# Turning the last two SiLU quarters with 0/1 matmuls between the gate matmuls of a hybrid encoder block

## The chip, the cores and the metric

The kernel runs on the 8 cores of one Trainium2 chip. Each core computes one half of one of four sequences, 2048 positions, and no core waits for another. The metric is device microseconds of the slowest core: 879.0 us, median of three runs (878.77 to 880.67).

## The reference

With z = RMSNorm(h), and p = z @ w_in split in value, gate and S5 input, the block is (cut to what matters here)

```
conv_out = silu(layernorm(depthwise_conv31(v * sigmoid(gate))))      # 512 channels
y        = gelu(bidirectional_ssm(u) + d_skip * u)                   # 512 channels
ssm_out  = y * sigmoid(y @ glu_w + glu_b)
h = h + concat(conv_out, ssm_out) @ w_out
h = h + relu(rmsnorm(h) @ w_ff1)^2 @ w_ff2
out = rmsnorm(h) without the 16 meta positions
```

## The kernel before

The stage in question lies between the recurrence and the feed-forward part, some 337 to 376 us after the start. Each engine runs a program of its own; semaphores tie them together, and all orders are written out by hand. `at("name", i)` is the count that a semaphore has once its i-th event is done.

Two tensors arrive there in a "group" layout: `gs` (the GELU's output) and `sil` (the SiLU's). A partition holds one of 8 time slots and one of 16 channels of a group; 32 groups and 256 time blocks lie along the free axis. The matmuls that follow need channels on the partitions and time along the free axis: `mixs` for the S5 half and `mixc` for the convolution half, each four quarters `c` of 128 channels by 2048 positions. There are two ways from one layout to the other:

- The bounce through DRAM. ScalarE issues one write per quarter (`back_write`, L269), then SyncE issues eight reads per quarter (`back_read`, L1587), one for each group of 16 channels. All four quarters of `sil` go this way (`yc`), and quarters 0 and 1 of `gs` (`ys`).
- `select(c)` (L480 to L497). 64 matmuls with a 0/1 matrix `selm`, each on a 32 by 32 tile of the array, write one quarter into four PSUM banks, and VectorE copies each bank to SBUF as bf16 (L1234). Quarters 2 and 3 of `gs` go this way. The two calls use the banks `SELB`.

Then `glu()` makes the gates: four blocks `b` of 512 positions, each with four output tiles `m` of 4 matmuls (L512). A block takes the four banks `GB[b % 2]`: 4, 5, 2, 3 for even blocks and 0, 1, 6, 7 for odd ones. ScalarE takes the sigmoid of each bank into one of two buffers `gsg` (L825), and VectorE multiplies it into `mixs` (L875). The sigmoid of tile n waits for the product of tile n - 2, and from block 2 on a gate matmul waits for the sigmoid of two blocks before.

`outproj(t)` (L516 to L534) is 16 matmuls for 128 positions: for each half of the 1024 output columns four on `mixs`, then four on `mixc`. Output tile 0 waits for each quarter of `mixc` (`yc_in0` to `yc_in3`). After `outproj(2)` the tiles alternate with the transposes of the next norm (L539), then comes the feed-forward part, 2048 matmuls of 512 columns.

SyncE's queue takes its DMAs in the order of the program: reads of `yc` 0 and 1, two tiles of the residual `h`, reads of `yc` 2 and 3, fourteen more tiles of `h`, then `gfin`. GpSimd waits for all four `yc` before it loads the first chunks of the feed-forward weights (`w1c`, `w2c`), since the second lies over the SiLU's input. `h` lies partly over `sil`: its tiles 12 to 15 of the loading order take `sil`'s place.

Of the kernel before, what the change touches and what calls it, by code (L numbers as in the profile page):

```python
# [9 lines left out]
ALU = mybir.AluOpType  # L10
# [40 lines left out]
def _emit(nc, known):  # L51
# [221 lines left out]
    def tensor_program(T):  # L273
# [206 lines left out]

        def select(c):

            if c == 2:
                T.wait_ge(*at("selm_in"))
                T.wait_ge(*at("ln_mul", 15))
                T.wait_ge(*at("gelu", (5, 1)))
            else:
                T.wait_ge(*at("gelu", (7, 1)))
            for a in range(2):
                for b in range(2):  # L490
                    for x in range(4):
                        for r in range(4):
                            j = (r + x) % 4
                            mm = T.matmul(pb[SELB[c][r]][32 * j:32 * j + 32, 256 * a:256 * a + 256], selm[32 * r:32 * r + 32, 48 * a + 16 - 16 * b:48 * a + 48 - 16 * b],
                                          gs[32 * r:32 * r + 32, 8 * c + 2 * j + b, :], start=b == 0, stop=b == 1,
                                          skip_group_check=True, tile_position=(32 * r, 32 * j))
            mm.then_inc(*sig("sel_mm", c))  # L497

        def glu():

            T.wait_ge(*at("gluw_in"))
            T.wait_ge(*at("ys_in0"))
            T.wait_ge(*at("ys_in1"))
            for b in range(4):
                T.wait_ge(*at("sel_v", (3, b)))
                for m in range(4):
                    if b == 1:
                        T.wait_ge(*at("sel_v", (3, m)))
                    if b >= 2:
                        T.wait_ge(*at("glu_sg", (b - 2, m)))  # L510
                    for k in range(4):
                        mm = T.matmul(pb[GB[b % 2][m]][:], gluw[:, k, m * 128:(m + 1) * 128], mixs[:, k, b * 512:(b + 1) * 512],  # L512
                                      start=(k == 0), stop=(k == 3))
                    mm.then_inc(*sig("glu_mm", (b, m)))

        def outproj(t):  # L516
            if t % 4 == 0:
                T.wait_ge(*at("mixg", (3, t // 4)))
            if t < 3:
                T.wait_ge(*at("glu_sg", ((2, 3), (3, 1), (3, 3))[t]))  # L520
            else:
                T.wait_ge(*at("resid", (t - 3, 1)))
            for half in range(2):
                for k in (4, 5, 6, 7, 0, 1, 2, 3):
                    if t == 0 and half == 0 and k == 4:
                        T.wait_ge(*at("wout_in"))
# [126 lines left out]
    def scalar_program(A):  # L653
# [219 lines left out]
    def vector_program(V):  # L873
# [350 lines left out]
        for i in range(16):  # L1224
# [3 lines left out]
            if i + 4 < 16:  # L1228
                ln_sub(i + 4)

        for c in (2, 3):
            V.wait_ge(*at("sel_mm", c))
            for r in range(4):
                V.tensor_copy(mixs[:, c, 512 * r:512 * r + 512], pb[SELB[c][r]][:]).then_inc(*sig("sel_v", (c, r)))  # L1234
        V.wait_ge(*so_far("sel_v"))
        for b in range(4):
            for m in range(4):
                V.wait_ge(*at("glu_sg", (b, m)))
                if m == 0:
                    V.wait_ge(*at("glu_mm", (b, 3)))  # L1240
                sl = mixs[:, m, b * 512:(b + 1) * 512]
                tt(sl, sl, gsg[m % 2][:], ALU.mult).then_inc(*sig("mixg", (m, b)))

# [134 lines left out]
    def gpsimd_program(G):  # L1378
# [145 lines left out]
    def sync_program(S):  # L1524
# [243 lines left out]
```

## Time and profile before

| | |
|---|---|
| median of 3 runs | 879.0 us |
| the profiled execution | 880.37 us |
| its slowest core | core 4, span 879.1 us |
| spans of all cores | 870.8 to 879.1 us |
| busy: TensorE, VectorE, ScalarE, GpSimd | 767.5, 493.1, 360.6, 396.3 us |

The profiled execution took 1.27 us more than the span of its slowest core, from the first instruction to the last. The page shows that slowest core. Busy shares are means over the whole program; what a change in one stage is worth is read from the waits in that stage.

### The profile page before, as it was taken

To read this page: it belongs to the slowest core of one execution; us is meant where nothing else is said; L and a number is where in the kernel's file an instruction comes from. 1 tells how busy PE (TensorE), PEld (TensorE's weight loads), DVE (VectorE), ACT (ScalarE), POOL (GpSimd) and SP (SyncE) were. 2 spreads that over 40 slices of the span, in tenths; PEclk is the share of its full clock that TensorE was granted. 3 is DMA by queue.
4 is the path that set the end of the run, shared out by engine and by line. 5 is a ranking of instruction groups with operands and counts; after the bars stand their busy time and mean duration, and the time that the engine had idled before them with its cause. 6 is when DMAs were issued, how large, how long until landed. Compare 5 with 4: busy or idle time off the path is not lost.

```text
span 879.1 us, 14794 instructions; the slowest of 8 cores (870.8 to 879.1 us)
## 1 busy us (share of the span) xinstructions
PE 767.5 (87%) x4643; PEld 384.4 (44%) x4712; DVE 493.1 (56%) x938; ACT 360.6 (41%) x592; POOL 396.3 (45%) x432
## 2 busy tenths in 40 slices
PE   0456667688988998799999999999999999999995
PEld 0323334345445585255544444444444444444442
DVE  4846875867888886456443534434243343433576
ACT  4978987633134548466611121111211112111553
POOL 3787894966899643000233333333323233232221
PEclk9988989999999999899999999999999999999998
DMA  8569986782239936892060603306033060230143
GB/s 234 164 185 219 195 162 134 142 107 48 77 87 99 132 96 181 215 257 70 1 97 0 97 1 45 52 1 97 0 42 56 1 96 1 37 61 1 72 168 145
DMA packets 62716, 85.15 MB, mean 97 GB/s; under 512 B 7824, under 2 KB 45840, under 8 KB 62640
## 3 DMA queue, kind: packets, MB, share of 16 engines
q1 hardware_dynamic: 46512, 60.93, 29.8%
q0 software_dynamic: 14544, 19.79, 15.4%
q10 hardware_dynamic: 1584, 3.48, 1.1%
q8 instruction: 40, 0.66, 0.3%
q14 instruction: 36, 0.29, 0.1%
HBM read 85.56 MB, written 18.40 MB: 118 GB/s over the span
## 4 chain that ended last, share of the span: by engine, by line
PE 68%; POOL 11%; issue 8%; ACT 7%; SPq 2%; DVE 2%; DMA 1%; ACTq 0%; POOLq 0%; DVEq 0%
PE p_pb L557 25%; PE p_pb L570 25%; PE p_pb L530 6%; SPq L1587 2%; ACT s_zt L659 2%; PE p_pb L306 2%; PE p_pb L476 2%; POOL s_ct L1380 2%; POOL s_cw L1380 1%; ACT s_wb L687 1%; ACT s_zt L664 1%; PE p_pb L385 1%; PE p_pb L427 1%; POOL s_pst L1305 1%; PE p_pb L437 1%
## 5 line engine op out<-in xcount | busy, mean ns | idle before, releaser
L875 DVE TENSOR_TENSOR s_h<-s_h,p_pb 128x512 f32<-128x512 f32 x280 | 189.8, 686 | 255.0 <-PE p_pb L570 245.2
L1380 POOL TENSOR_TENSOR s_hid<-s_rl 128x512 bf16<-128x512 f32 x128 | 132.3, 1038 | 320.7 <-ACT s_rl L843 320.7
L557 PE MATMUL p_pb<-s_zf,s_w1c 128*128 128x512 bf16 x1002 | 224.9, 379 | 1.2
L570 PE MATMUL p_pb<-s_w2c,s_hid 128*128 128x512 bf16 x1005 | 225.0, 379 | 1.0
L843 ACT ACTIVATE s_rl<-p_pb 128x512 f32<-128x512 f32 x128 | 75.9, 596 | 317.3 <-PE p_pb L557 308.0
L570 PEld LDWEIGHTS p_pb<-s_w2c,s_hid 128*128 128x128 bf16 x1024 | 100.2, 98 | 120.9 <-issue 0.6
L557 PEld LDWEIGHTS p_pb<-s_zf,s_w1c 128*128 128x128 bf16 x1024 | 100.0, 98 | 120.2
L306 PE MATMUL p_pb<-s_zsl,s_winu 128*128 128x512 bf16 x243 | 67.9, 426 | 13.0 <-ACT s_ust L680 10.8
L385 PE MATMUL p_pb<-s_zsl,s_winv 128*128 128x512 bf16 x250 | 55.9, 379 | 5.6 <-DVE s_usc L1083 3.9
L283 PE MATMUL p_pb<-s_ident,s_zt 128*128 128x128 bf16 (+1 forms) x264 | 24.0, 244 | 40.5 <-ACT s_zt L664 39.9
L664 ACT ACTIVATE s_zt<-s_xt,s_ss 128x1024 bf16<-128x1024 f32 (+1 forms) x33 | 38.0, 1153 | 21.2 <-POOL s_ss L1380 21.2
L306 PEld LDWEIGHTS p_pb<-s_zsl,s_winu 128*128 128x128 bf16 x256 | 25.9, 107 | 43.7 <-issue 25.4
L385 PEld LDWEIGHTS p_pb<-s_zsl,s_winv 128*128 128x128 bf16 x256 | 24.6, 98 | 36.2 <-issue 7.7
L283 PEld LDWEIGHTS p_pb<-s_ident,s_zt 128*128 128x128 bf16 (+1 forms) x264 | 18.9, 111 | 48.6 <-issue 48.1
L1380 POOL TENSOR_TENSOR s_cw<-s_ct,s_ct 128x1088 bf16<-128x1088 f32 x16 | 39.9, 2495 | 0.6
L530 PE MATMUL p_pb<-s_wout,s_mixc 128*128 128x512 bf16 x124 | 33.7, 389 | 6.5 <-DMA s_mixc<-scr_yc 6.3
L1380 POOL TENSOR_TENSOR s_ct<-s_pwre,s_cmat 128x1088 f32<-128x1088 f32 x16 | 34.3, 2147 | 2.9 <-ACT s_winu L741 1.5
L659 ACT ACTIVATE s_zt<-s_xt 128x1024 bf16<-128x1024 f32 (+1 forms) x33 | 34.6, 1048 | 1.9 <-PE p_pb L283 1.2
L1380 POOL TENSOR_TENSOR s_ct<-s_pwim,s_cmat 128x1088 f32<-128x1088 f32 x16 | 34.3, 2146 | 0.0
L530 PE MATMUL p_pb<-s_wout,s_mixs 128*128 128x512 bf16 x125 | 33.5, 389 | 0.2
L875 DVE TENSOR_TENSOR s_zf<-p_pb,s_pv 128x1024 bf16<-128x1024 bf16 x16 | 19.6, 1225 | 24.9 <-PE p_pb L539 24.9
L875 DVE TENSOR_TENSOR s_wsr<-p_pb,s_wt 128x512 bf16<-128x512 f32 x32 | 20.7, 681 | 15.2 <-PE p_pb L323 15.2
(201 smaller groups left out, 954.9 us busy)
## 6 DMA issues: line engine op xcount, KB each, us to landing
s_xt<-xl SPq DMA_DIRECT2D x32, 512.0 KB, 7.3
s_h<-xl SPq DMA_DIRECT2D x16, 512.0 KB, 14.2
s_w1c<-w_ff POOLq DMA_DIRECT2D x8, 1024.0 KB, 11.9
s_w2c<-w_ff POOLq DMA_DIRECT2D x8, 1024.0 KB, 11.3
out<-s_h SPq DMA_DIRECT2D x15, 512.0 KB, 2.6
s_wstv<-w_in SPq DMA_DIRECT2D x4, 1024.0 KB, 8.7
s_kf<-scr_rs SPq DMA_DIRECT2D x8, 384.0 KB, 18.9
s_wstu<-w_in SPq DMA_DIRECT2D x4, 512.0 KB, 12.2
```

The lines of the kernel that those rows point to most:

```text
L283: i = T.transpose(pbv[:, k * 128:k * 128 + nr], ZT[n % 2][:nr, k * 128:(k + 1) * 128], ident[:nr, :nr])
L306: mm = T.matmul(pb[i % 2][:], winu[:, k, c * 128:(c + 1) * 128], zrhs(kind, b, k), start=(k == 0), stop=(k == 7))
L385: mm = T.matmul(pb[VGB[v][half]][:, 0:n], winv[:, k, (1 - half) * 512 + c * 128:(1 - half) * 512 + (c + 1) * 128], zrhs(kind, b, k), start ...
L476: mm = T.matmul(byj[:, m], cw[64 * gi:64 * gi + 64, u, ri, e0:e0 + 8, :], st[64 * gi:64 * gi + 64, u, ri, :], start=False, stop=n == 8 and ...
L530: mm = T.matmul(pb[OPB[t % 3][half]][:, :], src[:, k % 4, t * 128:(t + 1) * 128], wout[:, k, half * 512:(half + 1) * 512], start=(k == 4), ...
L557: mm = T.matmul(pb[f][:, :], w1c[fc % 2][:, k, f * 128:(f + 1) * 128], zf[:, k, b * 512:(b + 1) * 512], start=(k == 0), stop=(k == 7))
L570: mm = T.matmul(pb[4 + n % 4][:, :], hid[step % 2][:, f, ti * 128:(ti + 1) * 128], w2c[fc % 2][:, f, half * 512:(half + 1) * 512], start=f ...
L659: A.activation(ZT[n % 2][:nr, :], XT[n % 4][:nr, :], AF.Square, scale=1.0 / 32.0, accum_out=ss[n % 4][:nr, 0:1]).then_inc(*sig("sq", n))
L664: A.activation(ZT[n % 2][:nr, :], XT[n % 4][:nr, :], AF.Identity, scale=ss[n % 4][:nr, 1:2]).then_inc(*sig("z", n))
L843: A.activation(rl[f % 2][:], pb[f][:, :], AF.Relu).then_inc(*sig("relu", (step, f)))
L875: return V.tensor_tensor(o, a, b, op=op)
L1380: return G.tensor_tensor(o, a, b, op=op)
```

## The change

Quarters 2 and 3 of `sil` no longer go through DRAM. `select` now takes its source and its banks, and is called four times. The code of both `glu()` and the calls of `select` is one function that runs: GELU quarters 2 and 3, gate block 0, SiLU quarter 2 into the banks of block 1, gate block 1, SiLU quarter 3 into the banks of block 2, gate blocks 2 and 3. VectorE copies the eight new banks into `mixc`: four ahead of the products of block 0, four between the products of block 1. The writes and reads of `yc` 2 and 3 are gone; SyncE's queue goes on with `h`, and waits for `sil_mm` 3 before tile 12 of it; GpSimd's first weight loads wait for `yc` 0 and 1 and the last SiLU.

```diff
-            for b in range(4):
-                T.wait_ge(*at("sel_v", (3, b)))
-                for m in range(4):
-                    if b == 1:
-                        T.wait_ge(*at("sel_v", (3, m)))
-                    if b >= 2:
-                        T.wait_ge(*at("glu_sg", (b - 2, m)))
-                    for k in range(4):
...
+            T.wait_ge(*at("sel_v", (3, 0)))
+            glu_block(0)
+            T.wait_ge(*at("sel_v", (3, 3)))
+            T.wait_ge(*at("silu", 11))
+            select(sil, GB[1], 2, "sil_mm")
+            T.wait_ge(*at("sil_v", (2, 3)))
+            glu_block(1)
+            T.wait_ge(*at("glu_sg", (0, 3)))
+            T.wait_ge(*at("silu", 15))
+            select(sil, GB[0], 3, "sil_mm")
+            T.wait_ge(*at("sil_v", (3, 3)))
+            glu_block(2)
+            T.wait_ge(*at("glu_sg", (1, 3)))
+            glu_block(3)
...
-                    if t == 0 and half == 0 and k < 4:
+                    if t == 0 and half == 0 and k < 2:
                         T.wait_ge(*at("yc_in%d" % k))
...
-            A.wait_ge(*at("silu", 4 * c + 3))
-            back_write(A, "yc", sil, c, 0, 8)
+            if c < 2:
+                A.wait_ge(*at("silu", 4 * c + 3))
+                back_write(A, "yc", sil, c, 0, 8)
...
+        V.wait_ge(*at("sil_mm", 2))
+        for r in range(4):
+            turned(mixc, GB[1], 2, r, "sil_v")
         V.wait_ge(*so_far("sel_v"))
-        for b in range(4):
+        for m in range(4):
+            gate(0, m)
+        for m in range(4):
+            V.wait_ge(*at("sil_mm", 3))
+            turned(mixc, GB[0], 3, m, "sil_v")
+            gate(1, m)
+        for b in (2, 3):
             for m in range(4):
...
-        G.wait_ge(*at("yc_in2"))
-        G.wait_ge(*at("yc_in3"))
+        G.wait_ge(*at("silu", 15))
...
-        for c in (2, 3):
-            S.wait_ge(*at("ycw%d" % c, 0))
-            back_read("yc", c, c + 1, 0, 8, mixc)
         for t in range(2, 16):
+            if t == 12:
+                S.wait_ge(*at("sil_mm", 3))
             h_load(t)
```

On TensorE, from the last turned GELU quarter to the first output tile, this stands before:

```order
L494 MATMUL p_pb<-s_gs,s_selm 32x256 x63
L512 MATMUL p_pb<-s_mixs,s_gluw 128x512 [waits gluw_in,ys_in0,ys_in1,sel_v]
L512 MATMUL p_pb<-s_mixs,s_gluw 128x512 x15
L512 MATMUL p_pb<-s_mixs,s_gluw 128x512 [waits sel_v]
L512 MATMUL p_pb<-s_mixs,s_gluw 128x512 x3
```

and this after (`sel_v` and `sil_v` are VectorE's copies out of PSUM, `glu_sg` ScalarE's sigmoids):

```order
L487 MATMUL p_pb<-s_gs,s_selm 32x256 x63
L495 MATMUL p_pb<-s_mixs,s_gluw 128x512 [waits gluw_in,ys_in0,ys_in1,sel_v]
L495 MATMUL p_pb<-s_mixs,s_gluw 128x512 x15
L487 MATMUL p_pb<-s_sil,s_selm 32x256 [waits sel_v,silu]
L487 MATMUL p_pb<-s_sil,s_selm 32x256 x63
L495 MATMUL p_pb<-s_mixs,s_gluw 128x512 [waits sil_v]
L495 MATMUL p_pb<-s_mixs,s_gluw 128x512 x15
L487 MATMUL p_pb<-s_sil,s_selm 32x256 [waits glu_sg,silu]
L487 MATMUL p_pb<-s_sil,s_selm 32x256 x63
L495 MATMUL p_pb<-s_mixs,s_gluw 128x512 [waits sil_v]
```

Before, one gate tile followed the other. Now a turned quarter stands ahead of block 1 and of block 2, and each of these blocks waits for the copies of the quarter ahead of it.

On VectorE, from the copies of the last GELU quarter to the products of block 1, this stands before:

```order
L1234 CAST s_mixs<-p_pb 128x512 x3
L875 TENSOR_TENSOR s_mixs<-s_mixs,s_gsg_168 128x512 [waits sel_v,glu_sg,glu_mm]
L875 TENSOR_TENSOR s_mixs<-s_mixs,s_gsg_169 128x512 [waits glu_sg]
L875 TENSOR_TENSOR s_mixs<-s_mixs,s_gsg_168 128x512 [waits glu_sg]
L875 TENSOR_TENSOR s_mixs<-s_mixs,s_gsg_169 128x512 [waits glu_sg]
L875 TENSOR_TENSOR s_mixs<-s_mixs,s_gsg_168 128x512 [waits glu_sg,glu_mm]
```

and this after:

```order
L1240 CAST s_mixc<-p_pb 128x512 [waits sil_mm]
L1240 CAST s_mixc<-p_pb 128x512 x3
L883 TENSOR_TENSOR s_mixs<-s_mixs,s_gsg_168 128x512 [waits sel_v,glu_sg,glu_mm]
L883 TENSOR_TENSOR s_mixs<-s_mixs,s_gsg_169 128x512 [waits glu_sg]
L883 TENSOR_TENSOR s_mixs<-s_mixs,s_gsg_168 128x512 [waits glu_sg]
L883 TENSOR_TENSOR s_mixs<-s_mixs,s_gsg_169 128x512 [waits glu_sg]
L1240 CAST s_mixc<-p_pb 128x512 [waits sil_mm]
L883 TENSOR_TENSOR s_mixs<-s_mixs,s_gsg_168 128x512 [waits glu_sg,glu_mm]
L1240 CAST s_mixc<-p_pb 128x512 [waits sil_mm]
L883 TENSOR_TENSOR s_mixs<-s_mixs,s_gsg_169 128x512 [waits glu_sg]
```

The four copies of SiLU quarter 2 come ahead of the products of block 0, and those of quarter 3 alternate with the products of block 1.

## Rows read from the trace of the kernel before

**Rows 1.** Spans and mean granted TensorE clock of single cores.
```profile
core 2: 877.5 us, clock 0.974
core 3: 870.8 us, clock 0.980
core 4: 879.1 us, clock 0.972
```
**Rows 2.** Timeline of TensorE, core 4 (start us, us, what, idle before, releaser).
```profile
337.08 0.83 PE L494 MATMUL p_pb<-s_gs,s_selm 32*32 32x256 bf16 x64 [0.57 <-ACT s_gs L800]
...
341.46 15.45 PE L512 MATMUL p_pb<-s_mixs,s_gluw 128*128 128x512 bf16 x62 [1.59 <-DVE s_mixs L1234]
356.75 1.03 PE L530 MATMUL p_pb<-s_wout,s_mixs 128*128 128x512 bf16 x4
...
360.53 0.38 PE L530 MATMUL p_pb<-s_wout,s_mixc 128*128 128x512 bf16 x1 [2.33 <-DMA s_mixc<-scr_yc]
364.91 0.58 PE L530 MATMUL p_pb<-s_wout,s_mixc 128*128 128x512 bf16 x1 [4.00 <-DMA s_mixc<-scr_yc]
...
375.81 0.61 PE L539 MATMUL p_pb<-s_ident,s_zt 128*128 128x128 bf16 x8
```
**Rows 3.** Timeline of TensorE, core 3.
```profile
340.21 13.97 PE L512 MATMUL p_pb<-s_mixs,s_gluw 128*128 128x512 bf16 x64 [1.37 <-DVE s_mixs L1234]
...
358.52 0.38 PE L530 MATMUL p_pb<-s_wout,s_mixc 128*128 128x512 bf16 x1 [1.30 <-DMA s_mixc<-scr_yc]
...
367.37 0.61 PE L539 MATMUL p_pb<-s_ident,s_zt 128*128 128x128 bf16 x8
```
**Rows 4.** Timeline of SyncE's queue, core 4.
```profile
347.95 11.94 SPq L1587 DMA_DIRECT2D s_mixc<-scr_yc  x16
359.94 14.75 SPq L1591 DMA_DIRECT2D s_h<-xl  x14
```
**Rows 5.** Timeline of VectorE, core 4.
```profile
338.02 4.88 DVE L1234 CAST s_mixs<-p_pb 128x512 bf16<-128x512 f32 x8 [3.07 <-PE p_pb L494]
347.73 1.29 DVE L875 TENSOR_TENSOR s_mixs<-s_mixs,s_gsg 128x512 bf16<-128x512 bf16 x2 [4.83 <-ACT s_gsg L825]
...
369.02 0.69 DVE L875 TENSOR_TENSOR s_h<-s_h,p_pb 128x512 f32<-128x512 f32 x1 [2.73 <-PE p_pb L530]
```
**Rows 6.** Timeline of VectorE, core 3, then core 2.
```profile
336.98 4.88 DVE L1234 CAST s_mixs<-p_pb 128x512 bf16<-128x512 f32 x8 [3.10 <-PE p_pb L494]
338.53 4.88 DVE L1234 CAST s_mixs<-p_pb 128x512 bf16<-128x512 f32 x8 [3.08 <-PE p_pb L494]
```
**Rows 7.** Timeline of ScalarE, core 4.
```profile
340.20 2.19 ACT L805 ACTIVATE s_sil<-s_yv 128x512 bf16<-128x512 f32 x4
342.90 2.19 ACT L805 ACTIVATE s_sil<-s_yv 128x512 bf16<-128x512 f32 x4 [0.51 <-ACT s_sil L805]
345.57 1.28 ACT L825 ACT_TABLE_LOAD   x1 [0.49 <-ACT s_sil L805]
346.87 1.26 ACT L825 ACTIVATE s_gsg<-p_pb,s_pv 128x512 f32<-128x512 f32 x2
372.98 1.15 ACT L836 ACTIVATE s_zt<-s_h,s_ss 128x1024 bf16<-128x1024 f32 x1 [0.36 <-DVE s_ss L1255]
```
**Rows 8.** Stretches of core 4 (us, busy of five engines, PEclk, DMA share, GB/s).
```profile
342.00:343.00 1.00, 1.00 (x4) 0.43 (x3) 0.89 (x2) 0.49 (x2) 0.00 (x0) 0.50 0.45 75
345.00:346.00 1.00, 1.00 (x6) 0.45 (x5) 0.00 (x0) 0.51 (x2) 0.00 (x0) 0.90 0.69 211
...
368.00:369.00 1.00, 1.00 (x4) 0.30 (x3) 0.00 (x0) 0.00 (x0) 0.00 (x0) 0.50 1.00 283
369.00:370.00 1.00, 1.00 (x6) 0.40 (x5) 0.69 (x1) 0.20 (x1) 0.00 (x0) 0.95 1.00 238
```
**Rows 9.** Timeline of TensorE, core 6.
```profile
360.34 0.51 PE L530 MATMUL p_pb<-s_wout,s_mixc 128*128 128x512 bf16 x1 [3.44 <-DMA s_mixc<-scr_yc]
...
370.87 0.61 PE L539 MATMUL p_pb<-s_ident,s_zt 128*128 128x128 bf16 x8
```

More of the change, by code:

```diff
@@ L215, in _emit @@
     OPB = [(2, 3), (0, 1), (6, 7)]
-    SELB = {2: (4, 5, 2, 3), 3: (0, 1, 6, 7)}
     GB = [(4, 5, 2, 3), (0, 1, 6, 7)]
@@ L479, in ssm_out, with select @@
                                     mm.then_inc(*sig("y_mm", (i, gi)))
[L481 to L488, printed above, removed]
+        def select(src, banks, c, done):
             for a in range(2):
@@ L493, in select, with glu_block, selections_and_gates @@
                             j = (r + x) % 4
-                            mm = T.matmul(pb[SELB[c][r]][32 * j:32 * j + 32, 256 * a:256 * a + 256], selm[32 * r:32 * r + 32, 48 * a + 16 - 16 * b:48 * a + 48 - 16 * b],
-                                          gs[32 * r:32 * r + 32, 8 * c + 2 * j + b, :], start=b == 0, stop=b == 1,
+                            mm = T.matmul(pb[banks[r]][32 * j:32 * j + 32, 256 * a:256 * a + 256], selm[32 * r:32 * r + 32, 48 * a + 16 - 16 * b:48 * a + 48 - 16 * b],
+                                          src[32 * r:32 * r + 32, 8 * c + 2 * j + b, :], start=b == 0, stop=b == 1,
                                           skip_group_check=True, tile_position=(32 * r, 32 * j))
-            mm.then_inc(*sig("sel_mm", c))
-        def glu():
+            mm.then_inc(*sig(done, c))
+        def glu_block(b):
+            for m in range(4):
+                for k in range(4):
+                    mm = T.matmul(pb[GB[b % 2][m]][:], gluw[:, k, m * 128:(m + 1) * 128], mixs[:, k, b * 512:(b + 1) * 512],
+                                  start=(k == 0), stop=(k == 3))
+                mm.then_inc(*sig("glu_mm", (b, m)))
+        def selections_and_gates():
+            T.wait_ge(*at("selm_in"))
+            T.wait_ge(*at("ln_mul", 15))
+            T.wait_ge(*at("gelu", (5, 1)))
+            select(gs, GB[0], 2, "sel_mm")
+            T.wait_ge(*at("gelu", (7, 1)))
+            select(gs, GB[1], 3, "sel_mm")
             T.wait_ge(*at("gluw_in"))
@@ L503, in glu @@
             T.wait_ge(*at("ys_in1"))
-            for b in range(4):
-                T.wait_ge(*at("sel_v", (3, b)))
-                for m in range(4):
-                    if b == 1:
-                        T.wait_ge(*at("sel_v", (3, m)))
-                    if b >= 2:
-                        T.wait_ge(*at("glu_sg", (b - 2, m)))
-                    for k in range(4):
-                        mm = T.matmul(pb[GB[b % 2][m]][:], gluw[:, k, m * 128:(m + 1) * 128], mixs[:, k, b * 512:(b + 1) * 512],
-                                      start=(k == 0), stop=(k == 3))
-                    mm.then_inc(*sig("glu_mm", (b, m)))
+            T.wait_ge(*at("sel_v", (3, 0)))
[12 more added lines that the diff above has]
+            glu_block(3)
         def outproj(t):
@@ L631, in tensor_program @@
             ssm_out(i)
-        select(2)
-        select(3)
-        glu()
+        selections_and_gates()
         outproj(0)
@@ L1229, in vector_program, with turned, gate @@
                 ln_sub(i + 4)
+        def turned(dst, banks, c, r, name):
+            V.tensor_copy(dst[:, c, 512 * r:512 * r + 512], pb[banks[r]][:]).then_inc(*sig(name, (c, r)))
+        def gate(b, m):
+            V.wait_ge(*at("glu_sg", (b, m)))
+            if m == 0:
+                V.wait_ge(*at("glu_mm", (b, 3)))
+            sl = mixs[:, m, b * 512:(b + 1) * 512]
+            tt(sl, sl, gsg[m % 2][:], ALU.mult).then_inc(*sig("mixg", (m, b)))
         for c in (2, 3):
@@ L1233, in vector_program @@
             for r in range(4):
-                V.tensor_copy(mixs[:, c, 512 * r:512 * r + 512], pb[SELB[c][r]][:]).then_inc(*sig("sel_v", (c, r)))
+                turned(mixs, GB[c - 2], c, r, "sel_v")
+        V.wait_ge(*at("sil_mm", 2))
+        for r in range(4):
+            turned(mixc, GB[1], 2, r, "sil_v")
         V.wait_ge(*so_far("sel_v"))
-        for b in range(4):
-            for m in range(4):
[L1238 to L1242, printed above, removed]
+        for m in range(4):
+            gate(0, m)
+        for m in range(4):
+            V.wait_ge(*at("sil_mm", 3))
+            turned(mixc, GB[0], 3, m, "sil_v")
+            gate(1, m)
+        for b in (2, 3):
+            for m in range(4):
+                gate(b, m)
         def resid_add(t):
```

## The prediction

> **What bounds the kernel now.** I read the spans of the cores first: from 870.8 to 879.1 us, with core 4 the last [rows 1]. Next came TensorE's timeline of core 4 through the stage of the change [rows 2]. The gate matmuls run to 356.75 and the output projection starts. Its first tile then stands still twice for DMA: 2.33 us for quarter 2 of `mixc` and 4.00 us for quarter 3, until 364.91. SyncE's queue shows why: the reads of quarters 2 and 3 are issued from 347.95 to 359.89 [rows 4], and the last of them has still to land. The first transposes of the next norm start at 375.81 [rows 2]. From there to the end of the span core 4 takes 879.1 - 375.81 = 503.3 us, and core 3, which gets there at 367.37 [rows 3], takes 870.8 - 367.37 = 503.4 us. So what follows is the same on both, and a core's span is the time of its first transposes plus 503.4. The whole question is when they start.
>
> I therefore count everything from the first of VectorE's eight copies of turned GELU quarters, which the change leaves where it is: 338.02 on core 4 [rows 5], 336.98 on core 3 and 338.53 on core 2 [rows 6]. From there to the first transposes core 4 takes 37.8 us, core 3 30.4 us.
>
> **What goes.** Two waits of 6.33 us in all, and what they do to the clock. While TensorE waits, its granted clock falls to 0.50, the 1.2 GHz level, and it is still there from 368 to 369, 3 us after work has begun again [rows 8]. Core 3 waited only 1.30 us, and its 41 matmuls from 358.52 to 367.37 took 8.85 us, 0.216 us each [rows 3]. Core 6 took 10.53 us for the same 41 [rows 9], core 4 10.90 us [rows 2]. So one fall of the clock ahead of dense work costs 1.7 to 2.05 us. I take 1.7.
>
> The writes and reads of the two quarters also go. ScalarE's last four SiLUs start some 0.5 us earlier, and so does what follows them: SiLU ends at 344.6, the table is loaded at 345.9 instead of 346.87 [rows 7]. SyncE's queue loses 11.94 us of issues [rows 4], so `h` is loaded earlier; its wait for the last turned quarter, which I place near 353, comes after ten tiles of h at 14.75 / 14 = 1.05 us each, at 358.5, and holds nothing up. GpSimd's two weight loads come earlier by some 14 us; they are first needed in the feed-forward part. No term of the sum hangs on these, and I cost them at nothing. The cover for `h` is that its first tile is wanted only near 368; if it were gone, the residual adds would be late by as much.
>
> **What comes, on core 4.** I take TensorE at its full clock first.
> - Gate block 0 starts 3.23 us after the first copy, as on core 3 (336.98 to 340.21) [rows 3, 6]; on core 4 that is 341.25 (two matmuls of the 64 lack a record there). 16 matmuls at 0.216: 344.70. The SiLU that it needs next ended at 342.39 [rows 7].
> - 64 turning matmuls: from their start to VectorE's first copy 338.02 - 337.08 = 0.94 us [rows 2, 5]. First copy of quarter 2 at 345.65.
> - Four copies at 4.88 / 8 = 0.61 [rows 5]: 2.44 us, and 3.23 - 5 x 0.61 = 0.18 us from the fifth copy to the matmul that waited for it. Block 1 starts at 348.3. TensorE has stood for 2.7 us.
> - Block 1 to 351.7. Behind the copies on VectorE's queue stand the four products of block 0, in pairs of 1.29 us [rows 5], the second pair after another two sigmoids: done by 351.1, in time. The turning of quarter 3 ends with its first copy at 352.7.
> - Ahead of block 2: four copies and, between them, three products of block 1, 4 x 0.61 + 3 x 0.65 = 4.4 us. With 0.18 block 2 starts at 357.2, and TensorE has stood for some 4.6 us.
> - Blocks 2 and 3, 32 x 0.216: 364.1. The sigmoids keep up.
> - Output tiles 0, 1 and 2, 48 x 0.216 = 10.4 us: first transposes at 374.5. What they need besides is the norm of tile 0. VectorE has still the four products of block 3 to do, to 367, then the residual add, to 368.5; from there to `s_zt` it was 374.13 - 369.71 = 4.4 us [rows 5, 7], so 372.9. In time.
>
> At full clock this is 374.5 against 375.8: 1.3 us won. All of TensorE's wait for DMA has gone, 6.3 us and a fall of the clock worth 2.05; in exchange there are 2 x 0.94 us of turning, 2.44 + 0.18 and 4.4 + 0.18 us of waits for VectorE, and the gate blocks, which used to run on ahead, are now in one chain with them.
>
> **The clock.** Full clock is the least likely part. TensorE stands for 4.6 us ahead of block 2, longer than the 4.00 of core 4 and the 3.44 of core 6 that both cost a fall [rows 2, 9]. So that one is sure: 1.7 us. Ahead of block 1 it stands for 2.7 us after 0.9 us of small tiles. And block 0 already runs at half clock on core 4, from 342 on, back by 346 [rows 8], after the waits around the GELU turns. Before, that was hidden: the first sigmoid came only at 346.87 [rows 7], whatever the clock, and core 4's gates took 15.3 us to the first output tile, core 3's, with no fall, 355.55 - 340.21 = 15.3 too. Now block 0 is on the path and the same fall costs its 1.7 us. It is not in the trace what 2.7 us of standing ahead of block 1 will do; the nearest rows are core 3's 1.30 us, which cost nothing, and core 6's 3.44, which cost 1.7. So each of blocks 0 and 1 costs 0 to 1.7. I take one of the two on the core that ends last: 374.5 + 1.7 + 1.7 = 377.9 on core 4, 39.9 us after its first copy.
>
> The Trainium skill bears on both halves of this. On TensorE: Matmul & The Clock Gate, under "HAM oscillation", has short bursts of matmuls between waits start cold each time. The rows agree for waits of 3.4 us and more, and not for core 3's of 1.30. By that rule blocks 0, 1 and 2 would each start slow, case C below. TensorEngine Tiling (Array Packing), under "PSUM Bottleneck", warns that packed tiles speed up TensorE only, so that the copies out of PSUM may become the limit, and advises to share them between ScalarE and VectorE. The trace agrees: 0.83 us for 64 matmuls, 2.44 us for the four copies of what they write [rows 2, 5]. By the matmuls alone the waits for VectorE would be absent and the sum 7.2 us lower; by the copies it is as above.
>
> **The sum.** The last core need not be core 4. Core 2 starts 0.51 us later [rows 6]: 338.53 + 39.9 = 378.4, so its span would be 881.8. Of eight cores one may have all three falls; I add 0.4 for that. 882.2 against 879.1 is +3.1 us. The profiled execution took 880.37 us, so 883.5 by its own time. The median of the runs before is 1.4 us under it. That gives 882.1 beside 879.0.
>
> **The rivals.** A difference under 0.2%, 1.8 us, is what a measurement of this kernel can't tell from none.
> - *A, the forecast: 882.1, slower.* For it: two falls of the clock on the path, one sure. Against: 3.1 us is the difference of large terms, each known to some tenths.
> - *B, only the sure fall.* Block 0 ran at full clock on core 3, 13.97 us for 64 matmuls [rows 3], and 2.7 us may not be enough for block 1. Then core 2 ends at 338.53 + 38.2 + 503.4 = 880.1, +1.0: 880.0, no change.
> - *C, three falls: blocks 0, 1 and 2 each start at the lower clock.* For it: core 4's block 0, and 2.7 us of standing lies nearer to core 6's 3.44 us than to core 3's 1.30. On core 2 that is 338.53 + 41.6 + 503.4 = 883.5, +4.4: 883.4. Against: core 3 had no fall in block 0. This is the case that the Trainium skill's rule on short bursts gives.
> - *D, the other side: not slower.* The mechanism is the clock again, at block 2. If the fall came late in the wait and were over early in block 2, or the 64 turning matmuls counted as work enough, none of the blocks would pay, and core 2 would end at 338.53 + 36.5 + 503.4 = 878.4, -0.7: 878.3. To be faster by more than 0.2% it needs in addition that the DMA waits which go were longer in the timed runs than in the profile, by 1 us; the price is then 877. It decides if TensorE stands ahead of block 2 for clearly less than core 6's 3.44 us. Against: 4.4 us of VectorE's queue.
> - *E, the exchange fails to exchange.* If `yc` 0 and 1 still landed last, the wait would stay. They are issued by 346.4 and the next two landed by 364.91, each read some 4 us after its issue; output tile 0 starts after 364. I give it nothing.
>
> **How the numbers follow.** A 0.46, B 0.27, C 0.14, D 0.13. A and C are slower; of B a small part is (a fall of 2.05 in place of 1.7, or one more tenth here and there), and of A as much may fall under 1.8 us. D is at two thirds within 0.2%, at one third faster. So slower 0.60, same 0.33, faster 0.07. The range that holds 8 in 10 goes from 878.9, just above D, to 884.2, C with falls of 2.05 us.
>
> **What would show it.** Right: no wait of TensorE on DMA in the output projection; a wait of some 2.7 us on VectorE's copies ahead of gate block 1 and of 4.6 us ahead of block 2; the granted clock at 0.50 in block 2 on every core; the first transposes 38 to 42 us after the first copy; 503.4 us from there to the end. Wrong: the first transposes less than 37.5 us after the first copy on the last core; blocks 2 and 3 in 6.9 us; a wait for `h`; or a tail that is no longer 503.4 us, which would mean that the earlier loads of `h` and of the weights cost or gave something that I hold to be nothing.

## The result, and the profile after

The changed kernel takes 884.3 us (median of four executions, 883.11 to 885.14; a fifth, of 940 us, was disturbed and is left out), the kernel before beside it 879.78 us (five executions, 878.77 to 880.67). The ratio is 1.0051, 95% interval 1.0039 to 1.0064: the change costs about 4.5 us. The forecast was 882.1 with a range to 884.2. The sign was right and the size was not: 3.1 us were forecast, and the time lies above the range.

The spans of the profiled execution come first. In the kernel before they lay 8 us apart [rows 1]; now all eight lie within 1.7 us:

```profile
core 2: 880.4 us, clock 0.975
core 3: 881.5 us, clock 0.969
core 4: 880.0 us, clock 0.969
core 5: 881.0 us, clock 0.969
core 7: 881.7 us, clock 0.973
```

The fastest core lost most: core 3 went from 870.8 to 881.5, core 4 only from 879.1 to 880.0. The mean of the eight went from 875.4 to 881.0.

TensorE's timeline of core 7, the last one, through the stage of the change (start us, us, what, idle before, releaser). It answers to [rows 2]:

```profile
339.66 0.83 PE L487 MATMUL p_pb<-s_gs,s_selm 32*32 32x256 bf16 x64 [1.13 <-ACT s_gs L807]
341.87 5.30 PE L495 MATMUL p_pb<-s_mixs,s_gluw 128*128 128x512 bf16 x16 [1.38 <-DVE s_mixs L1240]
347.10 0.84 PE L487 MATMUL p_pb<-s_sil,s_selm 32*32 32x256 bf16 x64
350.68 3.61 PE L495 MATMUL p_pb<-s_mixs,s_gluw 128*128 128x512 bf16 x16 [2.74 <-DVE s_mixc L1240]
354.22 0.84 PE L487 MATMUL p_pb<-s_sil,s_selm 32*32 32x256 bf16 x64
359.60 8.56 PE L495 MATMUL p_pb<-s_mixs,s_gluw 128*128 128x512 bf16 x32 [4.54 <-DVE s_mixc L1240]
368.00 1.03 PE L539 MATMUL p_pb<-s_wout,s_mixs 128*128 128x512 bf16 x4
...
378.36 0.61 PE L548 MATMUL p_pb<-s_ident,s_zt 128*128 128x128 bf16 x8
```

No wait for DMA is left in the output projection. In its place stand 2.74 us ahead of gate block 1 and 4.54 us ahead of block 2, both for VectorE. Block 0 takes 5.30 us and block 1 takes 3.61 for the same 16 matmuls, and blocks 2 and 3 together take 8.56 where two blocks at the quicker pace take about 7. What makes the difference is the clock, in the stretches of the same core (us, busy of five engines, granted clock, DMA share, GB/s); they answer to [rows 8]:

```profile
343.00:345.00 2.00, 2.00 (x7) 0.61 (x5) 0.52 (x1) 2.00 (x5) 0.00 (x0) 0.50 0.56 126
...
357.00:359.00 2.00, 0.00 (x0) 0.00 (x0) 2.00 (x5) 0.92 (x2) 0.00 (x0) 1.00 1.07 288
359.00:361.00 2.00, 1.40 (x4) 0.58 (x5) 1.05 (x2) 0.00 (x0) 0.00 (x0) 0.56 1.02 247
361.00:363.00 2.00, 2.00 (x7) 0.69 (x5) 0.00 (x0) 0.69 (x1) 0.00 (x0) 0.58 1.07 262
363.00:365.00 2.00, 2.00 (x11) 0.90 (x10) 0.18 (x1) 0.69 (x1) 0.00 (x0) 1.00 1.08 241
```

TensorE is busy for the whole 2 us of 361 to 363 and has only 7 matmuls in hand in them, against 11 from 363 to 365: the granted clock is 0.58 in the first stretch, near its lower level of 0.50 (1.2 GHz), and 1.00 (2.4 GHz) in the second. Such a stretch at 0.50 at the start of a block is called a fall of the clock below.

VectorE's timeline of the same core shows what TensorE waits for; its first row answers to [rows 5, 6], and the others are new or moved:

```profile
338.64 4.88 DVE L1240 CAST s_mixs<-p_pb 128x512 bf16<-128x512 f32 x8 [3.08 <-PE p_pb L487]
...
348.05 2.48 DVE L1240 CAST s_mixc<-p_pb 128x512 bf16<-128x512 f32 x4 [4.53 <-PE p_pb L487]
350.45 1.28 DVE L883 TENSOR_TENSOR s_mixs<-s_mixs,s_gsg 128x512 bf16<-128x512 bf16 x2
...
355.17 0.69 DVE L1240 CAST s_mixc<-p_pb 128x512 bf16<-128x512 f32 x1 [1.85 <-PE p_pb L487]
355.77 0.68 DVE L883 TENSOR_TENSOR s_mixs<-s_mixs,s_gsg 128x512 bf16<-128x512 bf16 x1
...
358.77 0.68 DVE L1240 CAST s_mixc<-p_pb 128x512 bf16<-128x512 f32 x1
```

The fourth copy of quarter 3 starts at 358.77, behind three products, and block 2 starts right after it.

From here on two lengths are used. X is the time from VectorE's first copy of a turned GELU quarter to the first transposes, here 378.36 - 338.64 = 39.72 us; the tail is from there to the end of the span, 881.7 - 378.4 = 503.3 us. A core's span is its first copy plus X plus the tail.

### The profile page after: what moved, and what is told of

Its sections match the earlier page's. It is cut to its first block, busy times and chain, and to the rows that moved or that the text cites. A ratio compares the mean times of both kernels' runs of the same rounds, so it can differ in the third digit from the quotient of the medians.

```text
span 881.7 us, 15100 instructions; the slowest of 8 cores (880.0 to 881.7 us)
## 1 busy us (share of the span) xinstructions
PE 775.1 (88%) x4840; PEld 386.6 (44%) x4840; DVE 498.0 (56%) x946; ACT 360.7 (41%) x592; POOL 396.4 (45%) x432
## 4 chain that ended last, share of the span: by engine, by line
PE 67%; POOL 14%; issue 8%; ACT 7%; DVE 3%; DMA 0%; ACTq 0%; POOLq 0%; DVEq 0%
PE p_pb L579 25%; PE p_pb L566 25%; PE p_pb L539 6%; POOL s_ct L1403 2%; ACT s_zt L666 2%; PE p_pb L495 2%; PE p_pb L305 2%; POOL s_cw L1403 2%; POOL s_yv L1523 1%; POOL s_ss L1403 1%; PE p_pb L384 1%; PE p_pb L426 1%; ACT s_wb L694 1%; POOL s_pst L1328 1%; PE p_pb L436 1%
## 5 line engine op out<-in xcount | busy, mean ns | idle before, releaser
L305 PE MATMUL p_pb<-s_zsl,s_winu 128*128 128x512 bf16 x256 | 70.6, 428 | 11.3 <-ACT s_ust L687 10.8
L322 PE MATMUL p_pb<-s_ident,s_wsr 128*128 128x128 bf16 x128 | 12.1, 251 | 20.4 <-ACT s_wb L694 20.4
```

The costliest lines, as they stand in the source:

```text
L305: mm = T.matmul(pb[i % 2][:], winu[:, k, c * 128:(c + 1) * 128], zrhs(kind, b, k), start=(k == 0), stop=(k == 7))
```

## The experiments

Theory M is that of the prediction: waits of 2.7 and 4.6 us for VectorE, and two falls of the clock. Eight runs were made, two of them without an edit: four side by side, with 19 executions of the kernel before (median 880.08), then four more with 19 others (880.56). The two groups therefore compare with each other to about 0.5 us.

**The changed kernel once more.** No edit.

> The changed kernel once more, for the spans of all cores in more executions. X is the time from VectorE's first copy of a turned GELU quarter to the first transposes of the next norm; it was 39.7 us on core 7, the last core of the changed kernel's profile. Theory M (the sum was right for one core, and its size was lost in how the last of eight cores and the median were taken): X lies between 38 and 42 us on every core, differs by multiples of about 1.7 us, the span of each core is the time of its first transposes plus 503.4 us, the slowest core of an execution lies between 881.5 and 884 us, the median time between 883.5 and 885.5. Rival N (something else in the timed executions costs 1 to 2 us that the profile does not show, such as DMA that now runs earlier): the time stands more than 2 us above the slowest core's span, or cores arrive together.

Measured: 884.24 us, ratio 1.0060 [1.0037, 1.0082]; spans from 879.8 to 882.2. One of its six executions took 890.72 us and pulls the ratio up; the others lie between 883.34 and 884.95. X lies from 39.45 to 39.91 us, with the tail at 503.4 to 503.6. The result repeats, and on every core so does the pattern, with one fall in block 0 or in block 1 and one at block 2. The kernel before, beside it, took not 879.0 but 880.

**Idle matmuls in the two waits.** The clock is to be kept up while TensorE waits; the filler writes banks that are empty at that point.

```
+        def filler(bank, n):
+            for _ in range(n):
+                T.matmul(pb[bank][:], gluw[:, 0, 0:128], wout[:, 0, 0:512], start=True, stop=True)
...
             select(sil, GB[1], 2, "sil_mm")
+            T.wait_ge(*at("wout_in"))
+            T.wait_ge(*at("glu_sg", (0, 0)))
+            filler(GB[0][0], 9)
             T.wait_ge(*at("sil_v", (2, 3)))
...
             select(sil, GB[0], 3, "sil_mm")
+            T.wait_ge(*at("glu_sg", (1, 0)))
+            filler(GB[1][0], 18)
             T.wait_ge(*at("sil_v", (3, 3)))
```

> The changed kernel with idle matmuls, whose results nobody reads: 9 of 512 columns while TensorE waits for the copies of SiLU quarter 2, 18 while it waits for those of quarter 3. The waits themselves stay as long as VectorE needs. Theory M: the clock no longer falls for blocks 1 and 2, only for block 0 on some cores; block 2 takes 3.5 us on every core, X 36.5 to 38.2 us, and the time is 3 to 3.5 us under the changed kernel's, about 881.5. Rival C (the waits cost by their length alone, the clock being low inside them and back with the work): no gain, 884.8; the granted clock is still 0.50 in block 2.

Measured: 882.14 us, ratio 1.0024 [1.0014, 1.0033]. TensorE of its last core, core 3, whose first copy is at 338.97:

```profile
342.20 5.30 PE L499 MATMUL p_pb<-s_mixs,s_gluw 128*128 128x512 bf16 x16 [1.37 <-DVE s_mixs L1249]
...
348.20 2.12 PE L494 MATMUL p_pb<-s_wout,s_gluw 128*128 128x512 bf16 x9
351.00 3.61 PE L499 MATMUL p_pb<-s_mixs,s_gluw 128*128 128x512 bf16 x16 [0.69 <-DVE s_mixc L1249]
...
355.31 4.06 PE L494 MATMUL p_pb<-s_wout,s_gluw 128*128 128x512 bf16 x18
359.92 7.07 PE L499 MATMUL p_pb<-s_mixs,s_gluw 128*128 128x512 bf16 x32 [0.55 <-DVE s_mixc L1249]
...
377.19 0.61 PE L557 MATMUL p_pb<-s_ident,s_zt 128*128 128x128 bf16 x8
```

Block 2 starts 20.95 us after the first copy, as in the changed kernel (359.60 - 338.64 = 20.96), but blocks 2 and 3 take 7.07 us where they took 8.56. The rest of the gain is block 1, which no longer falls on any core. On six cores, with no fall anywhere, X is 36.72; on cores 3 and 6, where block 0 falls, it is 38.21. The prediction's sum at full clock was 36.5. On the six cores the nine idle matmuls themselves end some 0.2 us after the copies (block 1 starts 348.37 - 337.84 = 10.53 us after the first copy on core 0, against 347.66 - 337.31 = 10.35 on core 5 of the changed kernel). So the sum of waits and matmuls stands within 0.2 us, and a fall in block 0 costs 38.21 - 36.72 = 1.5 us here. The gain of 2.1 us is short of the 3 to 3.5 expected. The mean of the cores in the timed executions went down by 2.7 us against the changed kernel (its execution at 890.72 left out), and the time by less, since in the profile the last core is again one with a fall.

**One bank, one wait.** Each gate tile of blocks 1 and 2 waits only for the copy that empties its own bank, not for all four.

```
-        def glu_block(b):
+        def glu_block(b, need=None):
             for m in range(4):
+                if need is not None:
+                    T.wait_ge(*at("sil_v", (need, m)))
...
-            T.wait_ge(*at("sil_v", (2, 3)))
-            glu_block(1)
+            glu_block(1, 2)
...
-            T.wait_ge(*at("sil_v", (3, 3)))
-            glu_block(2)
+            glu_block(2, 3)
```

> The changed kernel, but each gate tile of blocks 1 and 2 waits for the copy of its own bank alone and not for all four. Theory M: block 1 starts 1.8 us earlier and block 2 3.6 us earlier, with its last tile still behind the last copy, so 2.6 us earlier in effect: 4.4 us less at full clock, and with waits of about 0.9 us the clock falls in blocks 1 and 2 on few cores, another 1.7 to 3.4 us. X 32 to 34 us, time 877 to 878.5, 1 to 3 us under the kernel before. Rival V (VectorE's queue is the bound, whatever TensorE waits for): the end of the gates moves by less than 1.5 us, 883.5.

Measured: 878.58 us, ratio 0.9981 [0.9972, 0.9990]: 5.7 us less than the changed kernel, and 0.2% under the kernel before, just at what the prediction took for no difference. TensorE of core 7:

```profile
342.27 6.29 PE L497 MATMUL p_pb<-s_mixs,s_gluw 128*128 128x512 bf16 x16 [1.37 <-DVE s_mixs L1240]
...
350.27 3.61 PE L497 MATMUL p_pb<-s_mixs,s_gluw 128*128 128x512 bf16 x16 [0.94 <-DVE s_mixc L1240]
...
355.93 1.02 PE L497 MATMUL p_pb<-s_mixs,s_gluw 128*128 128x512 bf16 x4 [0.95 <-DVE s_mixc L1240]
357.12 1.02 PE L497 MATMUL p_pb<-s_mixs,s_gluw 128*128 128x512 bf16 x4 [0.17 <-DVE s_mixc L1240]
```

Waits of 2.74 and 4.54 us have become 0.94 and 0.95 and three of some 0.18, and no core falls at block 1 or 2 any more. X is 32.48 us without a fall, 4.2 us under the 36.72 with idle matmuls; the rest of the gain is falls that no longer come. With a fall in block 0 X is mostly 34.16. On core 7 block 0 took 6.29 us for its 16 matmuls, longer than the 5.30 of core 7 above, and X was 35.16: falls differ in length. Block 0's fall is left on six cores. It comes after the waits around the GELU turns, which the change didn't touch; the last experiment puts work into them.

**The ceiling.** The kernel before, with the writes and reads of SiLU quarters 2 and 3 left out. The output projection reads quarters 0 and 1 twice instead, so that this part of the output is not computed.

```
-                    if t == 0 and half == 0 and k < 4:
+                    if t == 0 and half == 0 and k < 2:
                         T.wait_ge(*at("yc_in%d" % k))
...
-            A.wait_ge(*at("silu", 4 * c + 3))
-            back_write(A, "yc", sil, c, 0, 8)
+            if c < 2:
+                A.wait_ge(*at("silu", 4 * c + 3))
+                back_write(A, "yc", sil, c, 0, 8)
...
-        for c in (2, 3):
-            S.wait_ge(*at("ycw%d" % c, 0))
-            back_read("yc", c, c + 1, 0, 8, mixc)
```

> The kernel before, with the writes and reads of SiLU quarters 2 and 3 left out and nothing in their place: the output projection reads quarters 0 and 1 twice, so this part of the result is not computed. The tiles of h and the first feed-forward weights are loaded earlier, as in the changed kernel. It gives the whole of what the removed waits are worth, before anything is paid for them. Theory M: output tile 0 goes on at once, X is 29.1 us, the span of the last core 338.5 + 29.1 + 503.4 = 871.0, time 872.4, 7 us under the kernel before; the tail stays 503.4 us. Rival N (the earlier loads cost something): the tail is longer than 503.4 us, or the gates later, and the time is 874 or more.

Measured: 873.82 us, ratio 0.9929 [0.9917, 0.9941]. TensorE of core 0, whose first copy is at 339.02:

```profile
342.25 13.97 PE L512 MATMUL p_pb<-s_mixs,s_gluw 128*128 128x512 bf16 x64 [1.37 <-DVE s_mixs L1235]
356.41 1.02 PE L530 MATMUL p_pb<-s_wout,s_mixs 128*128 128x512 bf16 x4 [0.19 <-ACT s_gsg L826]
...
366.77 0.61 PE L539 MATMUL p_pb<-s_ident,s_zt 128*128 128x128 bf16 x8
```

All that the bounce of these two quarters costs the kernel before is 6.3 us of 880, with the falls in block 0 left in. X is 27.75 on two cores, where 29.1 was expected: without the two writes the first sigmoid starts 346.79 - 339.02 = 7.77 us after the first copy in place of 8.85 (346.87 - 338.02) [rows 5, 7], and the gates take 356.41 - 342.25 = 14.2 us to the output projection in place of 15.3. The tail is still 503.3 to 503.7: earlier loads of `h` and of the feed-forward weights give nothing and cost nothing, as the prediction had it. One of its statements, that a fall in block 0 was hidden before, holds only with the writes in place. On the six cores with such a fall X is 29.1 (four cores) to 29.9, at least 1.3 us more: when ScalarE is ready for the first sigmoid sooner, the gates' clock is on the path even without the change.

**The kernel before once more.** No edit. The theory put to it, K, was that a core that comes late to its first copy has had its DMA waits cushioned before, since the transfers run on meanwhile; this would tell why the late cores lose more than 3.1 us.

> The kernel before, profiled once more. X is the time from VectorE's first copy of a turned GELU quarter to the first transposes. Theory K (the DMA waits are a cushion: the landing of SiLU quarter 3 does not follow the core's own lateness, so a core that is late at the first copy waits less): X is shorter on the cores with a late first copy, by about as much as they are late, and the first transposes lie closer together on the late cores than X alone would give; the mean over the cores lies 3 us or more under the last core. Rival (the waits add to lateness, as the forecast took it): X has nothing to do with the time of the first copy.

Measured: 880.85 us, ratio 1.0000 [0.9990, 1.0011], and K was refuted. Over the 16 cores of both profiles of this kernel the correlation of first copy and X is 0.00; X goes from 30.4 to 37.8 us with a mean of 35.0. Core 7 has its first copy at 336.90, the second earliest of the eight, and ends among the last (878.0), with X = 37.72; core 2 starts at 337.37 and has X = 31.31. Core 7's two waits for DMA, and then the longer of core 2's (the other is 0.83 us):

```profile
358.92 0.38 PE L530 MATMUL p_pb<-s_wout,s_mixc 128*128 128x512 bf16 x1 [2.02 <-DMA s_mixc<-scr_yc]
...
363.35 0.58 PE L530 MATMUL p_pb<-s_wout,s_mixc 128*128 128x512 bf16 x1 [4.05 <-DMA s_mixc<-scr_yc]
```

```profile
359.83 0.38 PE L530 MATMUL p_pb<-s_wout,s_mixc 128*128 128x512 bf16 x1 [1.25 <-DMA s_mixc<-scr_yc]
```

In the kernel before, then, the last core is mostly one with long waits and a fall of the clock, whatever its start. What this run did give is the base: ten more executions at 880.85, when 879.0 had been taken for it.

**Only quarter 2 turned by matmuls, bank by bank.** Quarter 3 goes by DRAM as before, its read in the place in SyncE's queue that quarter 2's had, so that block 2 waits for no copy of VectorE's, only for the sigmoids that free its banks.

```
+                if b >= 2:
+                    T.wait_ge(*at("glu_sg", (b - 2, m)))
...
-            T.wait_ge(*at("sil_v", (2, 3)))
-            glu_block(1)
-            T.wait_ge(*at("glu_sg", (0, 3)))
-            T.wait_ge(*at("silu", 15))
-            select(sil, GB[0], 3, "sil_mm")
-            T.wait_ge(*at("sil_v", (3, 3)))
+            glu_block(1, 2)
             glu_block(2)
-            T.wait_ge(*at("glu_sg", (1, 3)))
             glu_block(3)
...
         for t in range(2):
             h_load(t)
+        S.wait_ge(*at("ycw3", 0))
+        back_read("yc", 3, 4, 0, 8, mixc)
```

> Quarter 2 of the SiLU is turned on TensorE between gate blocks 0 and 1, each gate tile of block 1 waiting for its own bank; quarter 3 goes through DRAM as before, its reads now in the place of quarter 2's in SyncE's queue. Theory M: block 1 ends 12 to 13.7 us after the first copy, blocks 2 and 3 follow with the sigmoids and end near 19.5 to 21; quarter 3 lands where quarter 2 landed before, 19 to 22.7 us after the first copy, and is wanted 1.5 us into the output tile. X 31 to 33 us, time 874.5 to 877, 4 to 6 us under the kernel before. Rival (ScalarE and VectorE bound the gates once VectorE has four more copies): the gates end at 23 or later, time 878 or more.

Measured: 875.35 us, ratio 0.9942 [0.9929, 0.9955]. TensorE of core 6, which has no fall:

```profile
340.43 3.61 PE L499 MATMUL p_pb<-s_mixs,s_gluw 128*128 128x512 bf16 x16 [1.37 <-DVE s_mixs L1238]
...
345.76 10.52 PE L499 MATMUL p_pb<-s_mixs,s_gluw 128*128 128x512 bf16 x48 [0.94 <-DVE s_mixc L1238]
...
366.48 0.61 PE L546 MATMUL p_pb<-s_ident,s_zt 128*128 128x128 bf16 x8
```

The 48 matmuls of blocks 1 to 3 run without a stop, X is 29.27 on four cores, less than the 31 to 33 expected, and 30.8 to 31.8 where block 0 fell or the read of quarter 3 came 1.3 us late. Half of the change, with a wait per bank, is worth 5.2 us against the kernel before. Against the kernel with both quarters turned bank by bank (878.58) it is 3.2 us quicker, and X without a fall is shorter by as much (29.27 and 32.48): that is what turning quarter 3 ahead of block 2, behind VectorE's products, costs. Quarter 2 alone with one wait for all four banks was not run, nor was the earlier place of quarter 3's read without the turning.

**The copies shared.** ScalarE does two of each quarter's four copies, and VectorE does its two ahead of the products instead of between them. The blocks' waits for all four banks stay.

```
+                if n in (2, 6):
+                    c = 2 + n // 4
+                    A.wait_ge(*at("sil_mm", c))
+                    for r in (1, 3):
+                        A.copy(mixc[:, c, 512 * r:512 * r + 512], pb[GB[1 - n // 4][r]][:]).then_inc(*sig("sil_a", (c, r)))
...
+        V.wait_ge(*at("sil_mm", 3))
+        for r in (0, 2):
+            turned(mixc, GB[0], 3, r, "sil_v")
         for m in range(4):
-            V.wait_ge(*at("sil_mm", 3))
-            turned(mixc, GB[0], 3, m, "sil_v")
             gate(1, m)
```

> The changed kernel with two of the four copies of each SiLU quarter on ScalarE, VectorE's other two ahead of its products; TensorE waits for all four as in the changed kernel. It is the advice of the Trainium skill (TensorEngine Tiling, PSUM Bottleneck). Theory M, from the rows: VectorE's copy takes 0.61 us, ScalarE's sigmoid of one bank 0.63, so the wait ahead of block 1 goes from 2.7 to 1.5 us and the one ahead of block 2 from 4.5 to 1.5 us, X from 39.7 to about 35.5 at the same clock, and one fall of the clock less: X near 34, time 878 to 879.5. Rival (the copies on ScalarE delay its sigmoids, and VectorE's products wait for those): the second wait is over 3 us, time over 881.

Measured: 879.47 us, ratio 0.9989 [0.9977, 1.0001]. TensorE and ScalarE of core 5:

```profile
349.61 5.30 PE L495 MATMUL p_pb<-s_mixs,s_gluw 128*128 128x512 bf16 x16 [2.53 <-ACT s_mixc L837]
...
357.33 7.07 PE L495 MATMUL p_pb<-s_mixs,s_gluw 128*128 128x512 bf16 x32 [1.65 <-DVE s_mixc L1247]
...
347.24 1.27 ACT L840 ACTIVATE s_gsg<-p_pb,s_pv 128x512 f32<-128x512 f32 x2
348.39 1.07 ACT L837 CAST s_mixc<-p_pb 128x512 bf16<-128x512 f32 x2
```

The second wait has gone from 4.54 to 1.65 us and takes its fall with it. The first has only gone from 2.74 to 2.53, because ScalarE's copies stand behind its first two sigmoids (347.24), and block 1 still falls here, as on three more cores (X = 35.12; without a fall, on two cores, 33.4 to 33.6). Sharing, together with VectorE's copies ahead of its products, is worth 4.8 us against the changed kernel and makes it level with the kernel before; what each of the two gives was not measured apart. The Trainium skill's advice to share the copies out of PSUM between ScalarE and VectorE (TensorEngine Tiling (Array Packing), "PSUM Bottleneck") agrees with this: 879.47 against 884.24 us. Narrower waits gave at least as much without a second engine (878.58; the intervals of the two ratios overlap).

**Quarter 2 by matmuls, with the clock kept up ahead of block 0.** The kernel of two experiments ago, and nine idle matmuls.

```
             select(gs, GB[0], 2, "sel_mm")
+            T.wait_ge(*at("gluw_in"))
+            T.wait_ge(*at("wout_in"))
+            T.wait_ge(*at("gelu", (6, 1)))
+            filler(0, 4)
             T.wait_ge(*at("gelu", (7, 1)))
             select(gs, GB[1], 3, "sel_mm")
-            T.wait_ge(*at("gluw_in"))
+            T.wait_ge(*at("sel_v", (2, 0)))
+            filler(4, 5)
```

> As the kernel with quarter 2 turned and quarter 3 through DRAM, with 9 idle matmuls of 512 columns in addition, whose results nobody reads: 4 between the two turned GELU quarters, 5 between them and gate block 0. Theory M: the granted clock falls on no core ahead of block 0, block 0 takes 3.6 us everywhere, and the cores on which it fell win 1.7 us where the landing of quarter 3 does not bind: 0 to 1.7 us under the kernel without them, 873.5 to 876. Rival (the landing of quarter 3 binds on the last core): no difference.

Measured: 873.76 us, ratio 0.9926 [0.9911, 0.9940], the best of all: 6.8 us less than the kernel before beside it and 10.5 less than the changed one. TensorE of core 0, and a stretch of it in block 0:

```profile
338.36 1.02 PE L505 MATMUL p_pb<-s_wout,s_gluw 128*128 128x512 bf16 x4
...
340.10 1.25 PE L505 MATMUL p_pb<-s_wout,s_gluw 128*128 128x512 bf16 x5
341.54 3.61 PE L499 MATMUL p_pb<-s_mixs,s_gluw 128*128 128x512 bf16 x16 [0.19 <-DVE s_mixs L1247]
...
346.87 10.52 PE L499 MATMUL p_pb<-s_mixs,s_gluw 128*128 128x512 bf16 x48 [0.94 <-DVE s_mixc L1247]
...
359.74 0.38 PE L546 MATMUL p_pb<-s_wout,s_mixc 128*128 128x512 bf16 x1 [0.84 <-DMA s_mixc<-scr_yc]
...
368.59 0.61 PE L555 MATMUL p_pb<-s_ident,s_zt 128*128 128x128 bf16 x8
```

```profile
343.00:345.00 2.00, 2.00 (x10) 0.78 (x8) 0.19 (x1) 1.77 (x4) 0.00 (x0) 1.00 0.60 150
```

Block 0 takes 3.61 us, and from 332 to 384 us the granted clock is 1.00 on every core. X is 29.26 to 29.49 on six cores. Block 0's fall thus goes when TensorE has work in the waits ahead of it. This kernel, which computes everything, is as quick as the one that left the bounce out (873.82). A last wait for DMA, for quarter 3, shows on two cores (0.84 and 0.91 us).

## Why the size was missed, step by step

**What bounds the kernel: right.** The tail is 503.3 to 503.8 us on every core of every kernel, so each difference is one of first copy or of X.

**What goes and what comes: right in size.** In both profiles of the changed kernel the waits came out at 2.73 to 2.74 and 4.54 to 4.55 us on every core whose records there are complete (where one is missing the wait reads up to 0.4 longer); 2.7 and 4.6 were forecast. The full clock, which the filler brought about, gives X = 36.72 us where the sum said 36.5, and 0.2 of that is the idle matmuls' own.

**The clock: right in number, in part by luck.** The fall at block 2 was argued from rows and came on all 16 cores. One further fall came on each of the 16, in block 0 or in block 1 and never in both: in the first profile in block 0 on cores 0, 4, 6 and 7, and in block 1 on the other four. The prediction took one of the two as the middle between none and both, for the last core; it had no reason why it should be exactly one, and that it was so on every core is luck. Core 5 is one of the four with a fall in block 1:

```profile
340.54 3.61 PE L495 MATMUL p_pb<-s_mixs,s_gluw 128*128 128x512 bf16 x16 [1.38 <-DVE s_mixs L1240]
...
347.66 5.30 PE L495 MATMUL p_pb<-s_mixs,s_gluw 128*128 128x512 bf16 x16 [2.74 <-DVE s_mixc L1240]
...
358.27 9.16 PE L495 MATMUL p_pb<-s_mixs,s_gluw 128*128 128x512 bf16 x32 [4.54 <-DVE s_mixc L1240]
```

X is 39.45 to 40.32, with a mean of 39.94 in the first profile and 39.71 in the second; 39.9 was forecast. The rival with one fall and the one with three were wrong on every core. The rival with none, the other side, was wrong too, but its condition is borne out: it needed the wait ahead of block 2 to be clearly shorter than 3.44 us, and with one bank per wait (0.95 us) or shared copies (1.65 us) block 2 did start at the full clock, and the kernel was not slower.

The Trainium skill (TensorE: Matmul & The Clock Gate, "HAM oscillation") describes short bursts of matmuls between DMA waits of 3 to 5 us, each burst starting cold. Block 2 agrees: it starts at the lower clock behind a wait of 4.54 us. The prediction carried this over to blocks 0 and 1, whose waits of 1.38 and 2.74 us are shorter than those. Carried over, it would give X = 41.6 us, and the traces give at most 40.32.

**The sum: this step failed.** "The median of the runs before is 1.4 us under it. That gives 882.1" took 1.4 us off, the distance of one profiled execution (880.37) from the median of three others (879.0), as if every profile were 1.4 us above its kernel's median. It isn't. With five executions the kernel before stood at 879.78, with the 19 beside the first four experiments at 880.08, with ten of its own at 880.85. The profiled 880.37 was an ordinary execution, and two of the three shown (878.77 and 879.0) were low ones. On its own basis, before the subtraction, the forecast was 883.5, and the profiled execution of the changed kernel took 883.11, that of its second run 883.34. The same slip put the range too low: with 1.4 us added to both ends it would have held the time. The upper end has a slip of its own. It is said to be case C with falls of 2.05 us, but 36.5 + 3 x 2.05 = 42.65 us after core 2's first copy is a span of 338.53 + 42.65 + 503.4 = 884.6, 5.5 us over 879.1, so 884.5 and not 884.2.

The subtraction sets the level and leaves the forecast difference of 3.1 us as it was. Measured, the difference is 4.5 us beside five executions of the kernel before, and 4.2 us (884.24 - 880.08) in the second run beside nineteen. The difference was therefore forecast 1.1 to 1.4 us too small, and that lies in another term.

**A second term of the sum that was too small: the latest first copy.** The forecast took core 2's 338.53 as the latest of eight. In the ten profiles (eight different kernels) the latest was 338.53, 338.64, 338.90, 339.04, 339.08, 339.21, 339.30, 339.34, 339.35 and 339.47: the one in the first profile of the kernel before was the lowest of ten, and the mean is 339.1. This adds 0.55 us. 882.1 + 1.4 + 0.55 = 884.05, against 884.3 and 884.24 measured. The sum still holds 0.4 us for a core with three falls, and no profiled core had three; without them it is 883.65, and some 0.6 us stay unexplained. The latest start matters here because X no longer varies: in the kernel before, the last core is one with long waits, which need not be the one with the latest start, while in the changed kernel the latest start passes straight through to the end. In the timed executions the mean core of the changed kernel is 5.9 us slower than before and the last one only 4, since the last core was 3.4 us above the mean before and is 1.6 above it now (the execution at 890.72 left out).

**The earlier loads: right.** No wait for `h` appeared, and GpSimd's weight loads came earlier (their issue at 351.96 us on core 7, before 362.18) without a trace in the tail. In block 0, though, "hidden before" was true only as long as ScalarE's first sigmoid came last; in the kernel with the bounce left out the same fall cost 1.3 us.

What stays open is why, on each of the 16 cores, exactly one of blocks 0 and 1 falls. That core by core the one excludes the other is what the traces show; what decides which is not in them.

## What to carry to other kernels

Forecast on the basis of one kind of measurement. A difference worked out in one profile is added to the median of several executions; an offset between the two, seen once beside three executions, is noise until it has been seen again, and here it was 1.4 us beside a forecast effect of 3.1. Where the end is set by the last of eight cores, and the change makes all cores alike, the mean core loses more than the clock on the wall shows, and the latest start of one profile is a sample of one.

When matmuls take over work from a DMA, count the wait for the engine that empties their banks, and the clock it costs, before the matmuls: here 128 of them took 1.7 us, the waits 7.3 and the falls 3.2. A wait per bank in place of one for all four gave 5.7 us, and turning only the quarter whose copies stand behind nothing on VectorE's queue, with a wait per bank, gave 8.9 (875.35 against 884.24).

## What the runs showed of the hardware

Falls of TensorE's clock differ in length. Most cost 1.3 to 1.7 us: blocks 2 and 3 took 8.38 to 8.76 us on most cores of the changed kernel where they take 7.07 at full clock, and block 0 took 5.30 in place of 3.61. A few cost 2.1 to 2.7 us. On core 5 of the changed kernel the granted clock was down within the wait already, and blocks 2 and 3 took 9.16 us, where core 7 took 8.56:

```profile
355.00:357.00 2.00, 0.00 (x0) 0.00 (x0) 2.00 (x5) 1.27 (x2) 0.00 (x0) 0.68 1.05 277
...
359.00:361.00 2.00, 2.00 (x6) 0.73 (x5) 0.00 (x0) 0.69 (x1) 0.00 (x0) 0.50 1.05 269
...
363.00:365.00 2.00, 2.00 (x11) 0.94 (x10) 0.91 (x2) 0.12 (x1) 0.00 (x0) 1.00 0.99 256
```

On core 7 it was still 1.00 from 357 to 359, at the end of a wait of the same 4.54 us. So the same wait gives falls of different length on different cores; what sets the length was not tested.

Idle matmuls are a cheap remedy: 27 in the waits took 2.1 us off the time, though the first nine delayed block 1 by 0.2 us on most cores, and nine ahead of block 0 took off 1.6 us (875.35 to 873.76). With shared copies a wait of 2.53 us before block 1 cost a fall on four of the six cores whose block 0 had had none, and in the kernels with one bank per wait, waits of 0.94 us cost none on any core.
